# A decoder trunk: keeping x and the output by feature, and summing the norms over partitions

### What is the reference?

```python
def rms_norm(x, gain):
    y = xf * lax.rsqrt(jnp.mean(xf * xf, axis=-1, keepdims=True) + NORM_EPS)
    return (y * gain.astype(jnp.float32)).astype(x.dtype)

def hybrid_layer(...):
    sh1, sc1, gt1, sh2, sc2, gt2 = jnp.split(jax.nn.silu(c) @ w_ada + b_ada, 6, axis=-1)
    h = adaln(rms_norm(x, g_mix), sh1, sc1)            # h * (1 + scale) + shift
    q_a, k_a, v_a, q_b, k_b, v_b, gate_a, gate_b = jnp.split(h @ w_in, IN_OFFSETS, axis=-1)
    # q and k: rms_norm by head, then rope; A: window attention; B: block-sparse attention
    mixed = jax.nn.sigmoid(gate_a) * y_a + jax.nn.sigmoid(gate_b) * y_b
    x = x + gt1[:, None, :] * (mixed @ w_out)
    h = adaln(rms_norm(x, g_mlp), sh2, sc2)
    u = jnp.square(jax.nn.relu(h @ w_up))
    x = x + gt2[:, None, :] * (u @ w_down)
```

### What does the change do?

x, its spill and the output lie by feature in DRAM and on chip: eight tiles of 128 features x 512 tokens for each part. A norm is now eight squares on ScalarE, seven adds into one running tile (on GpSimd, for the first norm on VectorE), a split of that sum into bf16 high and low halves, two matmuls of TensorE with a matrix of 1/1024 that sum over the partitions and leave the mean on all of them, a root on ScalarE, eight products of x with the root on VectorE, and eight scalings with scale and shift, half on VectorE and half on ScalarE. The transposes and the gates' way through DRAM go. W_out and down tiles come out by feature, with weights and activations exchanged as the stationary and the moving side, and one VectorE instruction multiplies by the gate and adds to x. The diff, cut:

```diff
+        m, square, split, total, root, rows, out = norm_begin(l, w, s)
+        for k in range(8):
+            square(k, 'pool')
+            yield
+        split('pool')
+        yield
+        if not beside:
+            for i in range(4):
+                yield
+        t = ring.take('rstd', m + 1)
+        total(t)
+        yield
+        root(t)
         if beside:
-            square(0)
...
+            for k in range(4):
+                rows(k, 'dve')
+                rows(4 + k, 'dve')
+                for h in ((), (0,), (1, 4), (2, 5))[k]:
+                    out(h, 'dve' if h > 3 else 'act')
+                yield
+            out(3, 'act')
+            out(6, 'dve')
             yield
...
+            out(7, 'dve')
             yield
             return
-        for half in range(2):
-            square(2 * half)
+        for k in range(8):
+            rows(k, 'dve')
+            if k:
+                out(k - 1, ('dve', 'act')[k % 2])
...
+        out(7, 'act')
...
             for s in (1, 2, 3):
-                todo_norm[13 * (s - 1) + (5 if s == 1 else 0)] = s
+                todo_norm[13 * (s - 1)] = s
...
-            steps(pend, 2 if l == 0 and (6 < t < 13 or t in (13, 14, 26, 27)) or l and t in (12, 13) else 1)
+            steps(pend, 2 if l == 0 and t % 13 in (8, 9, 11) else 1)
...
         for v in rest:
+            steps(norms, 1)
+        for v in norms:
             pass
         norms = norm_steps(l, 2, 2, all8)
         for v in out_fill(3, 1, all8):
             steps(norms, 2)
-        norms = norm_steps(l, 2, 3, all8)
+        norms = chain(norms, norm_steps(l, 2, 3, all8))
...
-            if queue and next(queue[0], 0) == 0:
-                queue.pop(0)
-            if queue and next(queue[0], 0) == 0:
-                queue.pop(0)
+            for i in range(3 if pi < 120 else 2):
+                if queue and next(queue[0], 0) == 0:
+                    queue.pop(0)
...
-                steps(norms, 3)
+                steps(norms, 2)
...
-                elif it.k == 'ntr':
-                    if it.n == 0:
-                        e.wait_ge(sem['d_cb'], 16)
-                    e.wait_ge(sem[it.free[0]], it.free[1])
-                    for q in range(2):
-                        need(e, it.t[q])
-                        o = psh(it.t[q].b, 4, 256)
-                        for k in range(4):
-                            for t in range(2):
-                                kk = q * 4 + k
-                                ins = e.transpose(o[:, k, t * 128:(t + 1) * 128], xn[:, it.half * 2 + t, kk * 128:(kk + 1) * 128], identb)
-                        ins.then_inc(sem[it.t[q].full[0]], 1)
...
+                if it.k == 'nsm':
+                    if it.n == 0:
+                        e.wait_ge(sem['onec'], 1)
+                    e.wait_ge(sem['nlo'], it.n + 1)
+                    need(e, it.t)
+                    w = onec.to_broadcast([128, 128])
+                    e.matmul(ps(it.t.b, 512), w, hi, start=True, stop=False)
+                    e.matmul(ps(it.t.b, 512), w, lo, start=False, stop=True).then_inc(sem[it.t.full[0]], 1)
...
-                    w, u = dn_w(it.g, it.hf), ub(it.ub)
+                    w, u, jc = dn_w(it.g, it.j // 4), ub(it.ub), (it.j % 4) * 128
                     for f in range(8):
-                        ins = e.matmul(ps(it.t.b, 512), u[:, f, it.tq * 128:(it.tq + 1) * 128], w[:, f], start=f == 0, stop=f == 7)
+                        ins = e.matmul(ps(it.t.b, 512), w[:, f, jc:jc + 128], u[:, f], start=f == 0, stop=f == 7)
...
-                    if it.n:
-                        e.wait_ge(sem['ss'], it.n)
-                    e.activation(out=junk, in_=xt(it.s, it.tq), func=AF.Square,
-                                 accum_out=ss[:, it.s * 4 + it.tq:it.s * 4 + it.tq + 1]).then_inc(sem['ss'], 1)
+                elif it.k == 'nhl':
+                    e.wait_ge(sem['sad'], 7 * it.n + 7)
+                    if it.free is not None:
+                        e.wait_ge(sem[it.free[0]], it.free[1])
+                    e.copy(out=hi, in_=sum_).then_inc(sem['nhi'], 1)
+                elif it.k == 'nrt':
+                    tab('abs_reciprocal_sqrt_and_small')
+                    got(e, it.t)
+                    if it.n == 0:
+                        e.wait_ge(sem['d_cf'], 16)
+                    if it.p[0]:
+                        e.wait_ge(sem['xrd'], it.p[0])
+                    if it.p[1]:
+                        e.wait_ge(sem['xrp'], it.p[1])
+                    e.activation(out=rb, in_=ps(it.t.b, 512), func=AF.Abs_reciprocal_sqrt, bias=epsc).then_inc(sem['rstd'], 1)
+                elif it.k == 'nh' and it.kind == 'act':
+                    scaled_ready(e, it)
+                    a, b = scale_shift(it)
+                    e.activation(out=H(it.w, it.s)[:, it.j], in_=xr[:, it.j], func=AF.Identity, scale=a,
+                                 bias=b).then_inc(sem['hda'], 1)
...
                 elif it.k == 'gate':
+                    tab('exp_and_others')
...
+                elif it.k == 'nxr' and it.kind == 'dve':
+                    e.wait_ge(sem['rstd'], it.n + 1)
+                    if it.free is not None:
+                        e.wait_ge(sem[it.free[0]], it.free[1])
+                    e.tensor_tensor(out=xr[:, it.j], in0=xk(it.s, it.j), in1=rb, op=ALU.mult).then_inc(sem['xrd'], 1)
+                elif it.k == 'nh' and it.kind == 'dve':
+                    scaled_ready(e, it)
+                    a, b = scale_shift(it)
+                    e.tensor_scalar(out=H(it.w, it.s)[:, it.j], in0=xr[:, it.j], scalar1=a, scalar2=b, op0=ALU.mult,
+                                    op1=ALU.add).then_inc(sem['hd'], 1)
...
-                    e.wait_ge(sem['d_g'], 32 * it.l + (16 if it.k == 'cout' else 32))
-                    if it.n >= 2:
-                        e.wait_ge(sem['xadd'], it.n - 1)
-                    e.tensor_tensor(out=yt(it.n), in0=ps(it.t.b, 512), in1=G[:, it.hf * 512:(it.hf + 1) * 512],
-                                    op=ALU.mult).then_inc(sem['ytmp'], 1)
+                    x, j = xk(it.s, it.j), it.j
+                    if it.k == 'cout':
+                        e.wait_ge(sem['d_xr%d_%d' % (it.s, j // 2)], 16 * (it.l + 1))
+                        e.wait_ge(sem['adaf'], 1 if it.l == 0 else 7)
+                        gate = modv(it.l)[:, 16 + j:17 + j]
+                    else:
+                        e.wait_ge(sem['xadd'], it.n - 31)
+                        e.wait_ge(sem['adaf'], 4 if it.l == 0 else 10)
+                        gate = modv(it.l)[:, 40 + j:41 + j]
+                    e.scalar_tensor_tensor(out=x, in0=ps(it.t.b, 512), scalar=gate, in1=x, op0=ALU.mult,
+                                           op1=ALU.add).then_inc(sem['xadd'], 1)
...
+                elif it.k == 'nsa' and it.kind == 'pool':
+                    e.wait_ge(sem['sq'], 8 * it.n + it.j + 1)
+                    if it.j == 1:
+                        if it.n:
+                            e.wait_ge(sem['nlo'], it.n)
+                        e.tensor_tensor(out=sum_, in0=sqx(0), in1=sqx(1), op=ALU.add).then_inc(sem['sad'], 1)
+                    else:
+                        e.wait_ge(sem['sad'], 7 * it.n + it.j - 1)
+                        e.tensor_tensor(out=sum_, in0=sum_, in1=sqx(it.j), op=ALU.add).then_inc(sem['sad'], 1)
+                elif it.k == 'nhl' and it.kind == 'pool':
+                    e.wait_ge(sem['nhi'], it.n + 1)
+                    e.tensor_tensor(out=lo, in0=sum_, in1=hi, op=ALU.subtract).then_inc(sem['nlo'], 1)
...
-                elif it.k in ('cout', 'down'):
-                    e.wait_ge(sem['ytmp'], it.n + 1)
-                    if it.k == 'cout':
-                        e.wait_ge(sem['d_xr%d_%d' % (it.s, it.tq)], 16 * (it.l + 1))
-                    xh = xt(it.s, it.tq)[:, it.hf * 512:(it.hf + 1) * 512]
-                    if it.k == 'down':
-                        e.wait_ge(sem['xadd'], it.n - 8)
-                    e.tensor_tensor(out=xh, in0=xh, in1=yt(it.n), op=ALU.add).then_inc(sem['xadd'], 1)
 
 
```

More of the change, by code:

```diff
@@ L137, in add @@
         return it
-    state = dict(xn_free={}, hd={}, xadd={}, qk_s={}, v_done={}, at_free=None)
-    def norm_steps(l, w, s, ring, beside=False):
[L144 to L175, removed]
-        if beside:
-            square(0)
-            yield
[L180 to L207, removed]
@@ new lines, in make_plan, with norm_begin, square, split @@
+    state = dict(xr_free={}, hd={}, xadd={}, qk_s={}, v_done={}, at_free=None)
+    def norm_begin(l, w, s):
+        kw = dict(l=l, w=w, s=s, n=nxt('norm'))
+        made = {}
+        def square(k, kind):
+            ready = None if (l == 0 and w == 1) else state['xadd'][(s, k)]
+            add('nsq', j=k, ready=ready, **kw)
+            if k:
+                add('nsa', j=k, kind=kind, **kw)
+        def split(kind):
+            add('nhl', kind=kind, free=state.get('sum_full'), **kw)
+        def total(t):
```

(141 more changed lines are left out.)

114 lines of the change are left out of this document (29 added, 85 removed).

### What does the profiler show before the change?

The page is one execution under the profiler, slowest core; times in us unless marked ns, Lnnn a source line. Parts: engine busy times, 40 slices in busy tenths (PEclk is TensorE's granted clock), DMA queues, the critical chain, the costliest instruction groups (busy, mean ns, idle before and its releaser), DMA issues.

```text
span 2132.8 us, 42402 instructions; the slowest of 8 cores (2115.4 to 2132.8 us)
## 1 busy us (share of the span) xinstructions
PE 1984.8 (93%) x13132; PEld 948.1 (44%) x13132; DVE 1022.5 (48%) x1942; ACT 842.8 (40%) x1276; POOL 665.3 (31%) x641
## 2 busy tenths in 40 slices
PE   2779988999999999899999999899999999999997
PEld 1334544444444444344443344444444444444443
DVE  2568655342365344334566876443325543444433
ACT  2655455657544111111345654555664411111110
POOL 1466101010133444344446530010102433333334
PEclk9899999999999999999999999999999999999999
DMA  9886711010154544644671044001002421313112
GB/s 180 195 81 109 121 30 41 2 41 2 41 99 80 85 60 70 50 77 68 114 134 50 21 80 80 32 10 41 2 12 69 96 53 21 60 21 60 21 70 89
DMA packets 40974, 136.94 MB, mean 64 GB/s; under 512 B 8896, under 2 KB 9024, under 8 KB 33600
## 3 DMA queue, kind: packets, MB, share of 16 engines
q0 software_dynamic: 21936, 85.11, 25.8%
q1 hardware_dynamic: 18832, 49.13, 8.2%
HBM read 202.00 MB, written 17.32 MB: 103 GB/s over the span
## 4 chain that ended last, share of the span: by engine, by line
PE 83%; issue 4%; DVE 4%; DMA 3%; ACT 2%; POOL 2%; DVEq 0%; POOLq 0%; another core or an unknown queue 0%; ACTq 0%
PE PS L1015 20%; PE PS L1007 20%; PE PS L980 11%; PE PS L872 6%; PE PS L988 5%; PE PS L997 5%; PE PS L946 4%; DMA SB<-w_ada 3%; PE PS L924 3%; PE PS L892 2%; PE PS L920 2%; PE PS L859 1%; PE PS L878 1%; ACT SB L1069 1%; PE PS L882 1%
## 5 line engine op out<-in xcount | busy, mean ns | idle before, releaser
L1436 POOL TENSOR_TENSOR SB<-SB 128x512 f32<-128x512 f32 x320 | 407.6, 1274 | 1097.0 <-DVE SB L1355 1094.3
L1015 PE MATMUL PS<-SB 128*128 128x512 bf16 x2048 | 482.7, 379 | 2.4 <-DVE SB L1361 2.1
L1007 PE MATMUL PS<-SB 128*128 128x512 bf16 x2048 | 483.5, 380 | 0.2
L1115 ACT ACTIVATE SB<-PS 128x512 f32<-128x512 f32 x256 | 152.6, 597 | 685.2 <-PE PS L1007 679.4
L1102 ACT ACTIVATE SB<-PS 128x1024 bf16<-128x1024 f32 (+3 forms) x382 | 329.6, 914 | 160.5 <-PE PS L924 107.6
L1361 DVE SCALAR_TENSOR_TENSOR SB<-PS,SB 128x512 bf16<-128x512 f32 x256 | 176.9, 691 | 410.7 <-ACT SB L1115 410.7
L1015 PEld LDWEIGHTS PS<-SB 128*128 128x128 bf16 x2048 | 200.2, 98 | 245.8 <-issue 6.7
L1355 DVE TENSOR_TENSOR SB<-PS,SB 128x512 f32<-128x512 f32 x320 | 220.7, 690 | 171.9 <-PE PS L1015 110.8
L1007 PEld LDWEIGHTS PS<-SB 128*128 128x128 bf16 x2048 | 196.6, 98 | 230.4 <-issue 1.8
L980 PE MATMUL PS<-SB 128*128 128x512 bf16 x1024 | 247.8, 386 | 8.7 <-DVE SB L1345 6.2
L872 PE MATMUL PS<-SB 128*128 128x512 bf16 x808 | 215.7, 391 | 3.6 <-ACT SB L1069 2.9
(11 more groups left out here) (107 smaller groups left out, 1605.0 us busy)
## 6 DMA issues: line engine op xcount, KB each, us to landing
SB<-x SPq DMA_DIRECT2D x32, 512.0 KB, 7.9
SB<-w_up POOLq DMA_DIRECT2D x16, 1024.0 KB, 9.5
SB<-w_down POOLq DMA_DIRECT2D x16, 1024.0 KB, 9.7
SB<-w_ada POOLq DMA_DIRECT2D x24, 512.0 KB, 11.7
SB<-w_ada POOLq DMA_DIRECT2D x48, 256.0 KB, 4.4
SB<-w_kvq POOLq DMA_DIRECT2D x8, 1024.0 KB, 11.9
SB<-w_gate POOLq DMA_DIRECT2D x8, 1024.0 KB, 9.0
xsp<-SB SPq DMA_DIRECT2D x16, 512.0 KB, 4.3
```

The lines of the kernel that those rows point to most:

```text
L1007: ins = e.matmul(ps(it.t.b, 512), w[:, k, fc:fc + 128], h[:, k], start=k == 0, stop=k == 7)
L1015: ins = e.matmul(ps(it.t.b, 512), u[:, f, it.tq * 128:(it.tq + 1) * 128], w[:, f], start=f == 0, stop=f == 7)
L1436: e.tensor_tensor(out=xh, in0=xh, in1=yt(it.n), op=ALU.add).then_inc(sem['xadd'], 1)
```

### How fast was the old version?

| | |
|---|---|
| profiled execution | 2134.31 us, span of the slowest core 2132.8 us |
| TensorE matmul busy | 1984.8 us (93%) |
| VectorE, ScalarE, GpSimd busy | 1022.5 (48%), 842.8 (40%), 665.3 us (31%) |
| chain that ended last | PE 83%, issue 4%, VectorE 4%, DMA 3%, ScalarE 2%, GpSimd 2% |
| TensorE busy, 700 to 850 us (MLP) | 150.00 of 150 us |
| TensorE busy, 53 to 213 us (keys and queries, layer 0) | 131.7 of 160 us |

### What happened to the run time?

Change in run time: +2.4%.

The kernel with the change takes 2184.94 us in the median of its runs, against 2135.88 us for the kernel before on the same chip: a ratio of 1.0236, with a 95% interval of 1.0212 to 1.0259. It is slower by 2.4%, about 50 us. Some executions on this chip are disturbed (over 2270 us, of either kernel); the comparisons leave them out. The profiled execution took 2184.27 us, with a span of 2182.7 us on its slowest core.

The account below looks back on a forecast made before the run. TensorE, busy 93% of the span, was taken as the bound. 48 - 7 + 1.3 - 27 gave about 15 us, plus some 8 us from timely loads: 2134 - 23, near 2110 us, range 2085 to 2136.

Parts of the forecast that it names:

- 32.9 us of transposes and their waits: 480 transposes of 15 norms leave TensorE, with waits of 9.5 us for VectorE's scaling and 5.9 us on GpSimd: about 48 us.
- 7 us of sum matmuls: Each of the 15 norms brings TensorE two matmuls of 512 columns, at 0.236 us each: 7 us of added work.
- the matmuls with exchanged sides: W_out and down: exchanging stationary and moving sides keeps the count and length of the matmuls.
- 1.3 for the end: At the kernel's end the last GpSimd add leaves the path, a gain of about 1.3 us.
- 8 for loads that GpSimd issues on time: In the MLP GpSimd, freed of its adds, issues weight loads on time: some 8 us gained.
- the start, counted as nothing: At the start the first norm has slack behind the weights, so no gain or loss was counted.
- VectorE's tile of W_out and down: VectorE's 690 ns for each of these tiles was to stay about as it is.
- the new waits: Waits at the norms' sums and VectorE's products beside the keys take back 27 us over fifteen norms.
- about 1 us: New wait estimated for each of the eleven norms that are not beside the keys.
- The burst on VectorE: Beside layer 0's keys, eight products a norm, 5.5 us at 692 ns each, fall in four key steps before h is needed.
- strongest case for a slower kernel: Beside the keys, GpSimd's sums delay its product and VectorE's burst the chain: 15 us per norm in four, about 2155 us.

### Why was the prediction wrong?

**The main cause.** Each norm sums its eight squares with seven adds in a row on one engine, and the other engines stand in their order behind that sum. With six of the seven adds left out the kernel took 2130.79 us, a ratio of 1.0005 to the kernel before, where the changed kernel stands at 1.0236: the six cost 2.3%, about 49 us. An add takes 1.28 us on GpSimd and 1.43 us with the way to the next one, so a sum takes some 10 us; then come a copy on ScalarE (0.62 us), a subtraction on GpSimd (1.16 us) and TensorE's matmul. In the two stretches with attention, gates and W_out TensorE stood 9.9 and 11.2 us in front of the sum matmuls; without the six adds it no longer stood there, and the stretches were 10.7 and 12.5 us shorter. The down tiles' wait at the starts of the MLPs fell with it, from 22.7 to 10.3 us. GpSimd was busy for 33 of 380 us in each attention stretch, so what costs there is the wait and not GpSimd's time. The mean granted clock of the two stretches was 0.98 and 0.97 with the adds and 0.99 in both without; what share of the gain came by the clock was not parted. With all seven adds kept, but the squares freed from waiting for their two buffers, the kernel stayed at 1.0216, and ScalarE stood in front of the sum's copy for 48.4 us instead of 26.4: the buffers are not the cause. With adds and subtraction moved to VectorE in the eleven norms that lie neither at the start nor beside the keys, the kernel came to 1.0165.

Beside the keys the adds cost by another way. Without six of them the two stretches of keys and values shrank by 12.1 and 3.9 us, though TensorE stood 8.3 us in front of the sum matmuls of layer 0 with the adds and without them. What fell there is VectorE's wait for GpSimd's own product in the key steps, from 18.6 to 10.1 us in layer 0. That points to the time that the adds take from this product; it was not tried alone.

**What was right.** The prediction took 32.9 us of transposes and their waits off TensorE, put 7 us of sum matmuls on it, and left the matmuls with exchanged sides as they were (an up or down matmul took 380 ns in the mean before, and 380 and 381 after). It set the whole gain at 50 us (48 less 7, 1.3 for the end and 8 for loads that GpSimd issues on time). A good part of it is there: with six of the adds of each norm and the products beside the keys left out, and the loads of w_down put behind the reload of x, the kernel took 2103.04 us, a ratio of 0.9874, which is 27 us better than before, while TensorE still stood 29 us in three waits that are new or were small (10.7 us at the starts of the MLPs, 9.8 us for the scaled tiles, 8.8 us for sums). The loads came on time, as forecast: TensorE's waits for w_ada behind the start fell from 12.0 us to nothing, 9.7 us of them in the first MLP. Of the small terms the end gained 6.7 us instead of 1.3; the start, counted as nothing, took 63.0 to 66.0 us in the seven traces with the change, against 61.6; and VectorE's tile of W_out and down took 750 ns where 690 had been kept.

**The step that failed.** The prediction set the new waits at 3 to 5 us for each of the four norms beside the keys and about 1 us for each of the other eleven, 27 us in all. The two causes that were measured cost 2.3% and 1.3%, together some 77 us. The larger miss lies in the eleven norms away from the keys, for whose "about 1 us" the prediction had no row: without the six adds the two stretches with attention, gates and W_out shrank by 10.7 and 12.5 us and the two MLPs by 10.1 and 3.7, 37 us together instead of 11. In these stretches TensorE had been busy for 95% of the time and more, so there was little idle time for a wait to hide in. For the four norms beside the keys the prediction had 16 us; there the adds took 16 us and the products with the root another 21. The rest of the 75 us between the forecast and the time is the gain, 27 us instead of 50, and some 6 us of the products' price that lie in neither stretch beside the keys.

**The burst on VectorE.** Beside the keys eight products a norm now fall into three or four key steps on an engine that was busy for 43 of 53 us. The prediction named this and counted 0.692 us a product; there a product took 0.87 us in layer 0. It is dearer than counted: without these products the keys and values shrank by 14.3 us in layer 0 (three norms) and 7.1 us in layer 1 (one norm), 5 to 7 us a norm for this part alone, and the time came to 1.0106 of before. A key step is a loop through TensorE, ScalarE, VectorE and GpSimd, so a wait in one of them leaves the others idle: from 160 to 213 us TensorE was busy for 36.43 us instead of 48.65, and for 42.70 us without the products (the same time in each trace, not the same work). The mean granted clock of that stretch was 0.97 before, 0.89 with the change and 0.94 without the products.

**The way to the other side.** The prediction's strongest case for a slower kernel was the sums in front of GpSimd's own product in the key steps, with VectorE's burst behind it, 15 us for each of the four norms beside the keys and 2155 us in all. The place was named rightly, but the adds and the products together cost some 9 us a norm there. The time came out 30 us above that case: the eleven other norms, which it left at 1 us each, cost 26 us more, and the gain was 23 us smaller than set.

**A rival that fell.** VectorE now adds to x itself and so waits in its order for the reload of x (26.3 us in the trace after, where GpSimd had waited 2.6 us). With the loads that collide with that reload moved behind it, VectorE's wait fell to 8.1 us, the down tiles' wait behind it from 22.7 to 10.3 us, as far as without the six adds, and the kernel stayed at 1.0229. The wait is real, but no main cause; what took its place was not traced.

**The length of an add.** An add took 1279 ns on GpSimd and 688 on VectorE, 1.86 times as long. The Trainium skill, GPSIMD Engine Reference, section "Elementwise — side-by-side cycle accounting", puts a two-input add on GpSimd at 1.96 times VectorE's, for 2048 elements; the trace agrees nearly, for 512. With the eleven norms' adds on VectorE the kernel got back 0.7%, about 15 of the 37 us that these norms had cost: TensorE still stood 8.9 us in front of four of their sums, and VectorE had the adds as extra work.

### What carries over to other kernels?

When a change removes work from the engine that sets the time, price what takes its place by latency, not by busy time: 115 us of adds on an engine that was busy for 16% cost 49 us, most of it in stretches where engines that walk one plan in order stopped at the finished sum. A reduction over many tiles should not be a row of dependent instructions on the slowest engine; where the plan has no room for its whole length between the last square and the first use of the sum, the wait moves to the engine that is full. Another way to make the sum than a row of adds was not tried here. And an estimate of "about 1 us" for slack that no row shows deserves a wide range: multiplied by eleven norms it was 26 us too low, more than the 23 us that the forecast had as its gain.

### What did the runs show of the hardware?

A tiny VectorE instruction (64 x 8 elements) that follows the keys took 226 ns in the mean before and 604 ns after, when GpSimd's adds ran beside it; with six of seven adds left out it took 229 ns:

```profile
L1220 DVE TENSOR_SCALAR SB<-SB 64x8 bf16<-64x8 f32 (+1 forms) x16 | 9.7, 604 | 1.0 <-DVE SB L1208 0.2
```

```profile
L1222 DVE TENSOR_SCALAR SB<-SB 64x8 bf16<-64x8 f32 (+1 forms) x16 | 3.7, 229 | 1.0 <-DVE SB L1210 0.2
```

The first row is of the kernel after, the second of the kernel with six of seven adds left out. The Trainium skill, SBUF — State Buffer, section "SBUF: two separate sides", says that VectorE in some modes and GpSimd lock one pair of ports for a whole instruction, and the other one blocks; these rows agree, the longest of the tiny instructions at 1176 ns, below one add's 1279. Here it is 6 us of VectorE time in all, and no main cause.

One VectorE instruction that reads PSUM and x and writes x took 750 ns a tile, where the product with a broadcast gate took 690. The rest behind the last down tile shrank from 11.5 to 4.8 us, of which the GpSimd add that is gone (1.26 us) is only a part; where the other 5 us came from was not tried.
